# Four adaLN matrices by quarters of their rows, with one accumulation and one picking of rows per matrix

### Which function is being tuned?

```python
def modulation(cvec, w_ada, b_ada):
    m = (jax.nn.silu(cvec) @ w_ada + b_ada)[..., None, :]
    return jnp.split(m, N_MOD, axis=-1)
...
    sh1, sc1, g1, sh2, sc2, g2 = mods
    h = rms_norm(x, P['n_mix_pre']) * (1 + sc1) + sh1
    q, k, v, u, vb, ga, gb = in_projection(h, P)
    o_a = neighbourhood_attention(q, k, v, k_ctx, v_ctx, P['rpb'])
    y = merge_branches(o_a, u, vb, ga, gb, P)
    x = x + g1 * rms_norm(y, P['n_mix_post'])
    return ffn_residual(x, sh2, sc2, g2, P)
```

### Which lines change?

The four later matrices are stored and loaded by quarters of their rows (512 rows, all 2048 columns), a slab of the same size. The four strips of bank 0 now each hold a quarter of the columns and stay in accumulation over the four slabs of a matrix; one copy, four f32 matmuls against the new `sel8` (8 columns) and two adds follow per matrix. Bank 0 is kept out of the turn from attention's end on (seven banks). Four slabs instead of five come before attention; the last of these is used between two value tiles. Seven instead of six come in the gate quarters, so that the last one, (5, 3), stands behind the gate block of the last quarter; the second gate row goes out at that quarter's end, and its store is issued behind the loads of x. Matrices 0 and 1 stay as they were.

```diff
-        def slab_ada(m, s):
-            slab(("ada", m, s), (runs(w_ada[4 * m + s]), 0, 16, 512))
+        def slab_ada(m, part):
+            shape = (16, 512) if (m, part) in ADA_NO else (4, 2048)
+            slab(("ada", m, part), (runs(w_ada[4 * m + part]), 0) + shape)
...
-        QKV_ADA[2560].append(next(later))
-        slab_ada(*QKV_ADA[2560][1])
...
-                if cq <= 2:
+                if (cq, br) < (3, 1):
                     M_ADA[(cq, br)] = next(later)
                     slab_ada(*M_ADA[(cq, br)])
...
-            gates_out(1)
             for t in range(8):
...
+            gates_out(1)
...
+                G.affine_select(out=sel8.rearrange("p (s v) -> p s v", v=2), in_=sel8.rearrange("p (s v) -> p s v", v=2),
+                                pattern=[[-32, 4], [-1, 2]], compare_op=ALU.not_equal, fill=1.0, base=0, channel_multiplier=1)
...
+            def ada_quarter(m, kq):
+
+                w, = slab_in_use(("ada", m, kq))
+                if kq == 0:
+                    bank(0, "dve", "ada", 10 + m)
+                for k in range(4):
+                    for s in range(4):
+                        mm = T.matmul(banks[0][32 * s:32 * s + 32, :], lhsT=csb[:, 4 * kq + k, :], rhs=w[:, k, s * 512:(s + 1) * 512],
+                                      start=(kq == 0 and k == 0), stop=(kq == 3 and k == 3))
+                mm.then_inc(*tick("pe", "ada", m, kq))
+                slab_done(("ada", m, kq))
+                if kq == 3:
+                    mark("pe", "ada", 10 + m)
+                    small.append((10 + m, sel8))
...
-                    n = small.pop(0)
+                    n, pick = small.pop(0)
...
+                    nc_ = pick.shape[-1]
                     for j in range(4):
-                        mm = T.matmul(ps[:, 2 * j:2 * j + 2], lhsT=rtile[:, j * 128:(j + 1) * 128], rhs=sel,
+                        mm = T.matmul(ps[:, nc_ * j:nc_ * j + nc_], lhsT=rtile[:, j * 128:(j + 1) * 128], rhs=pick,
...
+                        if t == 7 and cs == 1:
+                            ada_quarter(*QKV_ADA[c0][0])
                 slab_done(("win", c0))
-                for ms in QKV_ADA[c0]:
-                    ada_small()
-                    ada(*ms)
+                if c0 in (1024, 1536, 2048):
+                    ada_quarter(*QKV_ADA[c0][0])
...
-            ada_small()
-
...
-            ada(*AFTER_ATT)
-            allb = list(range(8))
+            ada_quarter(*AFTER_ATT)
+            allb = list(range(1, 8))
...
-                    if cq <= 2:
-                        ada(*M_ADA[(cq, br)])
+                    if (cq, br) in M_ADA:
+                        ada_quarter(*M_ADA[(cq, br)])
...
-                if cq in (0, 2):
-                    i = cq // 2
+                if cq in (0, 3):
+                    i = cq // 3
...
+            def ada_whole(m, kq):
+                if kq < 3:
+                    return
+                n = 10 + m
+                dve.wait_ge("pe", "ada", n)
+                V.tensor_copy(out=rtile, in_=banks[0][:, :]).then_inc(*tick("dve", "ada", n))
+                dve.wait_ge("pe", "adaT", n)
+                for v in range(2):
+                    src = banks[1][:, 0:32].rearrange("p (j s v) -> p s j v", s=4, v=2)[:, :, :, v]
+                    V.tensor_tensor(out=MODS[:, m, :, v].rearrange("p (s j) -> p s j", j=4), in0=src,
+                                    in1=b_adaT[:, m, :].rearrange("p (s j) -> p s j", j=4), op=ALU.add).then_inc(*tick("dve", "mods", n, v))
+                mark("dve", "adaT", n)
...
+def _ada(w):
+
+    parts = w.reshape(2048, 6, 2048).transpose(1, 0, 2)
+    return np.concatenate([_runs(parts[m]) if m < 2 else parts[m].reshape(4, 4, 128, 2048) for m in range(6)])
```

More of the change, by code:

```diff
@@ L135, in emit_program @@
         sel = cf32(2)
+        sel8 = cf32(8)
         cvT = cf32(32).rearrange("p (k v) -> p k v", v=2)
@@ L223, in emit_program @@
         ADA_FIRST = [(m, s) for s in range(4) for m in (1, 0)]
-        ADA_LATER = [(m, s) for m in (2, 4, 3, 5) for s in range(4)]
-        ADA_NO = {ms: i for i, ms in enumerate(ADA_FIRST + ADA_LATER)}
+        ADA_LATER = [(m, kq) for m in (2, 4, 3, 5) for kq in range(4)]
+        ADA_NO = {ms: i for i, ms in enumerate(ADA_FIRST)}
         later = iter(ADA_LATER)
@@ L490, in consts @@
                     pool.wait_ge("pool", "sel", q)
+                G.memset(sel8, 0.0).then_inc(*tick("pool", "zero_sel8"))
+                pool.wait_ge("pool", "zero_sel8")
+                G.affine_select(out=sel8.rearrange("p (s v) -> p s v", v=2), in_=sel8.rearrange("p (s v) -> p s v", v=2),
+                                pattern=[[-32, 4], [-1, 2]], compare_op=ALU.not_equal, fill=1.0, base=0, channel_multiplier=1)
                 G.memset(csb, 0.0).then_inc(*tick("pool", "zero_csb"))
@@ L529, in pool_program @@
                 for i, (view, (src, _, _, _)) in enumerate(zip(slab_views(key), parts)):
-                    if src.shape[-1] == 2048:
+                    if src.shape[-1] == 2048 and view.shape[-1] == 512:
                         view = view.rearrange("p (r k) n -> p r (k n)", k=4)
@@ L593, in ada @@
                 slab_done(("ada", m, s))
-                small.append(n)
+                small.append((n, sel))
+            def ada_quarter(m, kq):
[11 more added lines that the diff above has]
+                    small.append((10 + m, sel8))
             def ada_small():
                 while small:
-                    n = small.pop(0)
+                    n, pick = small.pop(0)
                     pe.wait_ge("dve", "ada", n)
                     ps = bank(1, "dve", "adaT", n)
+                    nc_ = pick.shape[-1]
                     for j in range(4):
-                        mm = T.matmul(ps[:, 2 * j:2 * j + 2], lhsT=rtile[:, j * 128:(j + 1) * 128], rhs=sel,
+                        mm = T.matmul(ps[:, nc_ * j:nc_ * j + nc_], lhsT=rtile[:, j * 128:(j + 1) * 128], rhs=pick,
                                       start=True, stop=True)
@@ L807, in pe_program @@
                 slab_done(("win", c0))
-                ada(*G_ADA[c0])
+                ada_quarter(*G_ADA[c0])
             for si, c0 in enumerate((3072, 3584)):
@@ L1132, in ada @@
                 mark("dve", "adaT", n)
+            def ada_whole(m, kq):
[10 more added lines that the diff above has]
+                mark("dve", "adaT", n)
             def scale_of(dst, m, norm, name):
-                dve.wait_ge("dve", "adaT", ADA_NO[(m, 3)])
+                dve.wait_ge("dve", "adaT", 10 + m)
                 for v in range(2):
@@ L1252, in dve_program @@
                 for ms in QKV_ADA[c0]:
-                    ada(*ms)
+                    ada_whole(*ms)
                 if si == 1:
@@ L1291, in dve_program @@
                     n_ += 1
-                ada(*G_ADA[c0])
+                ada_whole(*G_ADA[c0])
                 if si == 1:
@@ L1336, in dve_program @@
                 for br in range(2):
-                    if cq <= 2:
-                        ada(*M_ADA[(cq, br)])
+                    if (cq, br) in M_ADA:
+                        ada_whole(*M_ADA[(cq, br)])
                         if (cq, br) == (0, 1):
@@ L1341, in dve_program @@
                             gate_of(0, 2, 1)
-                        if (cq, br) == (2, 1):
+                        if (cq, br) == (3, 0):
                             gate_of(1, 5, 3)
@@ L1511 @@
     shared = {
-        "w_ada": _runs(f(w_ada)[0]), "w_in": _runs(f(w_in)[0]), "w_pa": _runs(f(w_pa)[0]), "w_pb": _runs(f(w_pb)[0]),
+        "w_ada": _ada(f(w_ada)[0]), "w_in": _runs(f(w_in)[0]), "w_pa": _runs(f(w_pa)[0]), "w_pb": _runs(f(w_pb)[0]),
         "w_o": _runs(f(w_o)[0]),
```

### Where does the old version spend its time?

How to read it: one execution, slowest core, us unless ns; L and a number is a source line. 1 busy time by engine, 2 the same in 40 slices (tenths; PEclk the granted TensorE clock), 3 DMA queues, 4 the chain that set the end, 5 groups by cost and what they waited for, 6 DMA issues and landing times.

```text
span 1957.5 us, 22821 instructions; the slowest of 8 cores (1950.5 to 1957.5 us)
## 1 busy us (share of the span) xinstructions
PE 1836.3 (94%) x9332; PEld 881.2 (45%) x9332; DVE 420.2 (21%) x812; ACT 329.6 (17%) x667; POOL 121.4 (6%) x147
## 2 busy tenths in 40 slices
PE   2559999889999999999999999999999999999998
PEld 2324544554444444443554444444444444444443
DVE  2313110332452121214562000000000010001024
ACT  4002111653210011111442000000000000001010
POOL 1000000100000000000010000000000000000000
PEclk9669999899999999999999999999999999999999
DMA  9999699866987777776769478766776655646857
GB/s 240 171 170 190 113 174 163 135 105 101 151 137 123 126 127 128 116 134 130 172 158 123 54 75 86 72 73 73 85 83 62 80 65 81 87 74 104 111 110 265
DMA packets 157943, 236.23 MB, mean 121 GB/s; under 512 B 7888, under 2 KB 120592, under 8 KB 153232
## 3 DMA queue, kind: packets, MB, share of 16 engines
q0 software_dynamic: 146080, 181.15, 66.1%
q1 hardware_dynamic: 10608, 45.22, 7.4%
q10 hardware_dynamic: 1152, 8.39, 1.1%
HBM read 394.89 MB, written 21.00 MB: 212 GB/s over the span
## 4 chain that ended last, share of the span: by engine, by line
PE 85%; DMA 10%; DVE 2%; issue 1%; ACT 0%; SPq 0%; DVEq 0%; ACTq 0%; POOLq 0%
PE bank L609 63%; PE bank L920 12%; DMA big<-w_ada 5%; PE bank L610 5%; DMA big<-x1s 1%; PE bank L590 1%; PE bank L602 1%; PE bank L777 1%; DMA big<-xin 1%; DMA ys<-big 1%; PE bank L662 1%; DMA big<-w_down 1%; DMA big<-w_o 1%; DMA x1s<-big 1%; PE bank L875 1%
## 5 line engine op out<-in xcount | busy, mean ns | idle before, releaser
L609 PE MATMUL bank<-big 128*128 128x512 bf16 x5818 | 1318.0, 378 | 9.3 <-DVE big L1387 4.5
L609 PEld LDWEIGHTS bank<-big 128*128 128x128 bf16 x5818 | 569.1, 98 | 684.7 <-issue 25.8
L920 PE MATMUL bank<-big 128*128 128x512 bf16 x1408 | 304.2, 379 | 2.8 <-DMA big<-w_down 1.6
L920 PEld LDWEIGHTS bank<-big 128*128 128x128 bf16 x1408 | 137.6, 98 | 169.4 <-issue 3.7
L1426 DVE TENSOR_TENSOR big<-bank,big 128x512 bf16<-128x512 f32 x88 | 60.8, 692 | 544.1 <-PE bank L610 538.3
L610 PE MATMUL bank<-big 128*128 128x512 bf16 x422 | 159.1, 377 | 0.0
L1102 ACT ACTIVATE big<-bank 128x512 f32<-128x512 f32 x88 | 52.5, 597 | 545.5 <-PE bank L610 545.5
L1057 ACT ACTIVATE big<-bank 128x512 bf16<-128x512 f32 x64 | 38.2, 597 | 292.2 <-PE bank L610 292.2
L1126 DVE COPY big<-bank 128x512 f32<-128x512 f32 x24 | 16.6, 691 | 269.8 <-PE bank L590 269.6
L1438 DVE TENSOR_TENSOR big<-bank,big 128x512 f32<-128x512 f32 x32 | 22.1, 690 | 239.5 <-ACT big L1109 231.1
L590 PE MATMUL bank<-big 128*32 128x512 bf16 x384 | 31.1, 453 | 35.1 <-DMA big<-w_ada 35.1
(11 more groups left out here) (138 smaller groups left out, 797.8 us busy)
## 6 DMA issues: line engine op xcount, KB each, us to landing
big<-w_ada POOLq DMA_DIRECT2D x24, 2048.0 KB, 18.3
big<-w_in POOLq DMA_DIRECT2D x18, 2048.0 KB, 27.3
big<-w_gate POOLq DMA_DIRECT2D x22, 1024.0 KB, 15.8
big<-w_up POOLq DMA_DIRECT2D x22, 1024.0 KB, 20.8
big<-w_down POOLq DMA_DIRECT2D x14, 1408.0 KB, 14.0
big<-xin SPq DMA_DIRECT2D x18, 1024.0 KB, 11.8
x1s<-big ACTq DMA_DIRECT2D x8, 1024.0 KB, 5.0
big<-x1s SPq DMA_DIRECT2D x8, 1024.0 KB, 12.2
```

The lines of the kernel that those rows point to most:

```text
L609: T.matmul(ps, lhsT=lhs(k), rhs=rhs(k), start=(k == 0), stop=False)
L920: mm = T.matmul(ps[:, :], lhsT=actT[t // 4][:, k0 + k, (t % 4) * 128:(t % 4 + 1) * 128], rhs=w[:, k, :], start=(kk == 0 and k == 0), stop= ...
```

### What were the times without the change?

| | before |
|---|---|
| median of 3 runs | 1963.34 us |
| the three runs | 1958.58, 1963.34, 2171.06 us |
| profiled execution, its own time | 1958.56 us |
| its span, slowest core (all cores) | 1957.5 us (1950.5 to 1957.5) |
| PE busy | 1836.3 us (94%) |
| DVE / ACT / POOL busy | 420.2 / 329.6 / 121.4 us |
| chain that ended last: PE / DMA / DVE | 85% / 10% / 2% |
| granted TensorE clock, mean by core | 0.971 to 0.975 |
| strip matmuls of the adaLN slabs, L590 | 384, busy 31.1 us, idle before 35.1 us |
| f32 matmuls of `ada_small`, L602 | 192, busy 28.6 us, idle before 11.4 us |

### What happened to the run time?

Run time stayed within half a per cent, down by 0.39%.

| | before | after |
|---|---|---|
| median of 5 runs | 1963.34 us | 1953.11 us (1952.69 to 1954.57) |
| ratio, after to before | | 0.9961, 95% interval 0.9947 to 0.9976 |
| profiled execution, its own time | 1958.56 us | 1954.49 us |
| its span, all cores | 1950.5 to 1957.5 us | 1934.2 to 1953.4 us |
| median span of the 8 cores | 1953.8 us | 1944.6 us |

The kernel is 0.39% faster, about 7.6 us, which counts as the same by a bound of 2%. The forecast was 1946 us.

The account below looks back on a forecast made before the run. TensorE, busy 94% of the span, was taken as the bound. Savings of 10.4 us for rounds and 5.1 us ahead of attention made 15.5 us, less 1 to 2 us of waits: from 1958.6 and 1963.3 to 1946 us, range 1939 to 1957.

Parts of the forecast that it names:

- I allow 1 to 2 us of waits: From 803 us, the moved slab's 2.1 MB ahead of w_o raise DMA share from 0.72 to 0.81, costing 1 to 2 us.
- The price of a round, 0.85 us, and 1.9 us of waits for the copy: Outside attention's start, ten rounds fewer at about 0.85 us, 8.5 us, plus most of 1.9 us of waits: 10.4 us saved.
- The queue ahead of attention: Ahead of attention, 8.0 us of two slabs and two rounds become a 0.9 us wait, slabs going elsewhere: 5.1 us saved.
- Seven banks cost nothing: Seven banks at 3.45 us a group leave 24 us for an eviction of 0.6 to 0.7 us: no cost.
- The rival on the other side: Third matrix quarter before attention and w_o both land late, clock falls in the pauses: 1975 us; no chance of its own given.

Follow-up runs that it names:

- the other two with four rounds: The kernel after with w_pb issued ahead of the second w_o slab, ratio 0.9914; the kernel after with the last adaLN slab left out, ratio 0.9887.
- the five kernels without that queue: The kernel after, plain (0.9961), with w_pb earlier (0.9914) or last adaLN slab left out (0.9887); the kernel before with slab moved (0.9999) or moved plus w_pb earlier (0.9989).

### Why was the forecast too low?

**The forecast and the result.** The change turns sixteen rounds of copy, eight f32 matmul instructions and adds into four, one per matrix instead of one per slab. The forecast was 15.5 us saved less 1 to 2 us of new waits, and 1946 us. (From the mean of the two times it started from, 1961 us, that sum gives 1946.5 to 1947.5; the slip is small.) Measured were 1953.1 us, 0.9961 of before (0.9947 to 0.9976), a gain of about 7.6 us. The direction was right, and so was what the change takes out of TensorE's queue; the gain was half of what was forecast.

**The step that failed: "I allow 1 to 2 us of waits"** for the slab that moves behind the last quarter's gate block. TensorE waited 3.0 to 10.6 us, by core, for the last w_pb slab (the second branch projection's), which the kernel before never waits for; on the slowest core 9.1 us, then 2.3 us of matmuls at the lower clock (granted clock 0.79 from 870 to 884 us, between its levels of 1.2 and 2.4 GHz, after the pause). With the other waits of the stretch, 560 to 930 us, that core lost 12.8 + 2.3 us; before, it lost 4.8 there, leaving aside a round's wait of 0.8. That is 10.3 us more, where 1 to 2 had been allowed. This is the main cause of the missing half. The moved slab shifts the ring: the first slab of w_o (the output projection) no longer goes out at 813 us but waits with two others for a gate block's place, 5 MB go out at 832 us, and w_pb stands behind them for 35.9 us instead of 16.7. With w_pb alone issued ahead of the second w_o slab, nothing else changed, no core waited for it and the kernel took 1945.0 us, 0.9914 of before, close to the forecast. The same edit in the kernel before gave 1.0024 (0.9991 to 1.0056), so this is not a gain of the order by itself. The slab's move alone, with all sixteen rounds kept, brought waits of 4.2 to 11.1 us for w_pb; as a whole that kernel was no slower (0.9999, 0.9974 to 1.0023), as it won 5.5 us ahead of that stretch and lost 7.8 in it.

**How the step went wrong.** It took the DMA share of a 127 us window, 0.72, and added 2.1 MB spread evenly. The share after is 0.73, as harmless on average; but it is 1.03 to 1.04 from 848 to 884 us, where the kernel before had 0.99 and then 0.10. What mattered was not how much was to be moved but what stood ahead of the one slab that was due first. The Trainium skill, DMA: Bandwidth & Descriptors, section "Issuing engines are not separate DMA queues", says that transfers from SyncE, ScalarE and GpSimd run on the same 16 DMA engines and interleave. The trace agrees: SyncE's two 1 MB loads of the gate rows fall in the same stretch, and their median to landing goes from 10.9 to 15.8 us.

**The price of a round, 0.85 us, and 1.9 us of waits for the copy.** From 430 to 803 us, ten rounds with 9.6 us busy and 1.9 idle became two with 2.0 and 0.8, so by the rows this step held. From attention's start to the spatial matmuls the time went from 198.0 to 192.1 us, but only part of that is rounds: attention itself, where no round was taken out, went from 71.2 to 69.1, and the stretch behind it, where five rounds became one, from 126.9 to 122.8. In the two kernels with the moved slab and all sixteen rounds that stretch took 126.2 and 125.2 us, in the other two with four rounds 122.7 and 122.9. Not settled is the worth of the twelve rounds taken together from whole times: the kernel after against the move alone differs by 0.0038, some 7 us, with w_pb early in both by 0.0075, some 15 us, each with an interval of about a third of a percent. The rows price it at about 12 us (12 rounds at 0.85 and the waits), between the two. The same two pairs of profiled executions give about 9 and 10 us, added up over the stretches with rounds in them from the first large group of matmuls to the second norm; so the price by the rows may be 2 to 3 us too large.

**The queue ahead of attention.** Two slabs and two rounds in 8.0 us were to shrink to one wait of 0.9 us. In the trace after, the last value tile ends, ScalarE evicts, and attention starts 1.04 us behind it. Held. The stage's median fell by 5.4 us where this and two rounds, less the slab that stays in it, make 7.8. Part of the rest are waits for w_in blocks, 1.4 to 2.7 us on seven cores after, none to 1.9 us before. What the step left out is the clock: before, attention began at a granted clock of 0.52 to 0.66 (350 to 360 us, by core), after at 0.83 to 1.00. Attention took 71.2 us before and 69.1 to 70.6 us in the five kernels without that queue, an uncounted gain of 0.6 to 2.1 us that hides part of the loss.

**Seven banks cost nothing**, though one of the eight stays out of the turn. Held as far as the waits show: in the second half of the kernel no wait of the slowest core on an eviction is longer after than before (VectorE 1.6 against 1.9 us ahead of the output projection, 2.0 against 4.5 at the FFN's start). It was not tried alone.

**The rival on the other side**, 1975 us, had two transfers land late, the third adaLN quarter before attention and w_o, and the clock fall in the pauses. It named the right thing, pauses in which the clock falls, but that quarter came in time, and w_o too (0.4 us of waits at most); what was late was the w_pb slab behind w_o. That cost half the gain, not all of it.

### What carries over to other kernels?

When a slab moves in a ring of buffers, every later slab changes its place and the moment it may start; write down, for the next three or four issues, when each is released, what goes out with it, and when each is due. An average DMA share of 0.7 says nothing of a slab that is due 42 us after 5 MB were released ahead of it: look at windows of some 15 us just ahead of each due time. Issue by due time, not by the order in which places come free.

### What did the runs show that was not expected?

The eight cores stand in four pairs, 0 and 1, 2 and 3, and so on, and in each pair the core that released its w_o slabs later (each counted from its own start) paid more. In the kernel after, cores 0, 3, 4 and 6 released them at 820.8 to 824.6 us and waited 3.0 to 4.2 us for w_pb; cores 1, 2, 5 and 7 released them at 829.2 to 832.0 and waited 8.5 to 10.6. Here are cores 0 and 1, the same window, PE's columns and then clock, DMA share and GB/s:

```profile
core 0: us, PE busy (x), PEclk, DMA share, GB/s
832.00:848.00 16.00, 16.00 (x76) 1.00 1.04 191
...
core 1: us, PE busy (x), PEclk, DMA share, GB/s
832.00:848.00 16.00, 16.00 (x76) 1.00 1.01 156
```

With the DMA engines as busy, core 1 moved 156 GB/s and core 0 191, though the two were not at the same transfers. In the kernel with only the slab's move it was again the later of each pair, now cores 0, 3, 4 and 6, with 9.5 to 11.1 us against 4.2 to 6.9. The Trainium skill, HBM Reference, introduction and section "Specifications (TRN2)", says that two NeuronCores share one HBM domain and its bandwidth; the pattern agrees with that, though no run here had one core of a pair idle, and the cause is not shown. The consequence for the metric: the spans of the cores, 7 us apart before, are 19 us apart after, and the slowest core sets the time. The median core gained 9.2 us, the slowest 4.1 in the profiled executions.
